# Forget gates computed with features on partitions, decay by running products, first loads split by row, light tiles in whole tiles

## The edit

The forget gates are computed transposed, with features on partitions and frames along the free axis: the weights stand and the activations move, 12 products for each block of rows as before. The reciprocal root of each frame is spread over the partitions by one product with ones. The decay of a key becomes a running product along the free axis (a scan on VectorE over the frames taken backwards, for which the host reverses the window's earlier frames), in place of logarithm, high and low parts, 40 products with the triangle or ones, and exponential; 32 turns on TensorE bring the scaled keys back to frames on partitions. The turns of the own rows' gates fall away. The lower bound is loaded as one column for each head instead of rows spread over 128 partitions, the triangle is not loaded, and the gain of the recurrence's norm is applied where its output is turned. The first piece's loads and splits go row by row, and in the first eight pieces the splits stand ahead of other work on ScalarE and VectorE. Light tiles come whole, in the numbers of a list, and the level products of the recurrence are placed by the planner's time instead of four pieces later.

```diff
 
+LIGHT_TILES = (6, 4, 5, 4, 4, 4, 3, 4, 5, 4, 5)
+
...
@@ -90,9 +93,9 @@
...
     rest = heavy[X_PARTS + 4:]
-    groups = len(rest) // 2 + 1
-    for i in range(groups):
-        order += light[i * len(light) // groups:(i + 1) * len(light) // groups] + rest[2 * i:2 * i + 2]
+    for i, n in enumerate(LIGHT_TILES):
+        first = sum(LIGHT_TILES[:i]) * CK // PK
+        order += light[first:first + n * CK // PK] + rest[2 * i:2 * i + 2]
     return order
...
@@ -259,39 +262,40 @@
...
     for i in range(X_PARTS):
-        at(max(i - 2, 0), ("squares", i))
-    at(5, ("round_ones",))
+        at(max(i - 1, 1), ("squares", i))
     at(6, ("mean", "win"))
     at(6, ("lower_bound",), act=1)
-    at(7, ("root", "win"))
+    at(7, ("root", "win"), ("spread_root",))
     for c in range(2):
         e = END["f", c]
         at(e, ("forget", c))
-        for t in range(TT + 1):
-            at(behind(e, max(3 * t - 2, 0)), ("forget_log", c, t), act=1)
+        for j in range(TT):
+            at(behind(e, 3 + 3 * j), ("forget_scan", c, j), act=-1)
+        at(behind(e, 14), ("own_kept", c))
         for t in range(TT):
-            at(behind(e, 17 + 3 * t), ("decay", c, t), pe=-1)
+            at(behind(e, 15 + 2 * t), ("keys_spread", c, t), pe=-1)
...
+    at(behind(e, 53), ("own_logs",))
+    at(behind(e, 54), ("queries",), pe=-1)
+    at(behind(e, 55), ("scan",), act=1)
     for n in range(NL + 1):
-        at(behind(e, 60 + 3 * n), ("level", n), pe=4)
+        first = behind(e, 56 + 3 * n)
+        at(first, ("level", n), pe=behind(e, 56 + 3 * n + 3) - first)
     at(END["i", 0], ("values", 0))
-    at(behind(e, 64 + 3 * NL), ("state", 0), pe=-1)
+    at(behind(e, 60 + 3 * NL), ("state", 0), pe=-1)
...
@@ -507,6 +509,12 @@
...
                 def x_part(i):
+                    if i == 0:
+
+                        for k in range(PK):
+                            sp.dma_start(x_raw[:, k], a["x_win"][:, k]).then_inc(S(f"x_first{k}"), 16)
+                            sp.dma_start(raw[0][:, k * N:(k + 1) * N], a["w_in"][FIRST_BLOCK["f"]][:, k * N:(k + 1) * N]).then_inc(S(f"w_first{k}"), 16)
+                        return
...
@@ -572,9 +577,9 @@
                 def bank_wait(b):
 
                     if b == ("f", 1):
-                        pe.wait_ge(S("forget_sig"), TT)
+                        pe.wait_ge(S("forget_scaled"), TT)
                     elif b == ("i", 0):
-                        pe.wait_ge(S("forget_sig"), 2 * TT)
+                        pe.wait_ge(S("forget_scaled"), 2 * TT)
...
@@ -620,6 +626,18 @@
...
+                    if p == 0:
+                        for k in range(PK):
+                            for half in range(2):
+                                if half == 0:
+                                    pe.wait_ge(S("h_split"), k + 1)
+                                pe.wait_ge((hi_ready, lo_ready)[half], 1) if k else pe.wait_ge(S(("first_hi", "first_lo")[half]), 1)
+                                w = (high[HI_PLACE[0]], low[0])[half][:, k * N:(k + 1) * N]
+                                for j in range(TT):
+                                    for x in range(2 - half):
+                                        last = pe.matmul(bank[j], w[:, j * P:(j + 1) * P], hl[:, k, :, x, :], start=k == half == x == 0, stop=False)
+                        last.then_inc(piece_done, 1)
+                        return
                     pe.wait_ge(hi_ready, SPLIT[p] + 1)
                     for half in range(2):
                         if half:
@@ -627,6 +645,12 @@
                         for k in range(k0, k0 + m):
                             f = slice((k - k0) * N, (k - k0 + 1) * N)
                             w = (high[HI_PLACE[SPLIT[p]]][:, f], low[n][:, col + (k - k0) * N:col + (k - k0 + 1) * N])[half]
+                            if b[0] == "f":
+                                for j in range(TT):
+                                    for x in range(2 - half):
+                                        last = pe.matmul(bank[j], w[:, j * P:(j + 1) * P], hl[:, k, :, x, :], start=p == FIRST[b] and half == 0 and k == 0 and x == 0,
+                                                         stop=p == END[b] and half == 1 and k == k0 + m - 1)
+                                continue
...
@@ -636,37 +660,29 @@
                 def mean(name):
                     if name == "win":
                         pe.wait_ge(S("sq_summed"), 1)
-                        pe.wait_ge(S("ones_ready"), 2)
+                        pe.wait_ge(S("ones_ready"), 1)
...
                         last.then_inc(S("sums_ready"), 1)
+                        pe.matmul(bank[6], ones[:, :].bitcast(F32), sq_sum[:, :], start=True, stop=True).then_inc(S("sums_spread"), 1)
...
-                def decay(c, t):
-                    pe.wait_ge(S("log_lo"), TT * (c + 1))
+                def keys_spread(c, t):
+                    pe.wait_ge(S("keys_scaled"), TT * (c + 1))
                     u = TT * c + t
                     if u >= 2:
-                        pe.wait_ge(S("decayed"), u - 1)
-                    for j in range(t, TT):
-                        rows = slice(0, OWN) if j == LAST else slice(0, P)
-                        lhs = (after if j == t else ones)[rows, :]
-                        for x, o in enumerate((log_hi, log_lo)):
-                            last = pe.matmul(bank[6 + t % 2], lhs, o[rows, j, :], start=j == t and x == 0, stop=j == LAST and x == 1)
-                    last.then_inc(S("decay_sum"), 1)
+                        pe.wait_ge(S("keys_in_rows"), u - 1)
+                    rows = lower if t == LAST else slice(0, P)
+                    for j in range(TT):
+                        last = pe.transpose(bank[6 + t % 2][rows, j * P:(j + 1) * P], forget_f[:, j, t * P:t * P + rows.stop], ident[:, :])
+                    last.then_inc(S("keys_turned_up"), 1)
...
@@ -694,7 +710,9 @@
                         pe.wait_ge(S("level_taken"), n - 1)
                     else:
 
-                        pe.wait_ge(S(("own_keys", "q_ready")[n]), 1)
+                        pe.wait_ge(S(("ob_ready", "q_ready")[n]), 1)
+                    if n == NL - 1:
+                        pe.wait_ge(S("own_keys"), 2)
                     for h in range(HEADS):
                         f = slice(h * OWN, (h + 1) * OWN)
...
@@ -832,18 +850,23 @@
...
+                def first_high():
+                    act.wait_ge(S("gains_in"), 16)
+                    for k in range(PK):
+                        act.wait_ge(S(f"x_first{k}"), 16)
+                        act.activation(hl[:, k, :, 0, :], x_raw[:, k, :].rearrange("p (t n) -> p t n", t=TT), ACT.Copy,
+                                       scale=gains[:, k:k + 1]).then_inc(S("h_hi"), 1)
+                        act.wait_ge(S(f"w_first{k}"), 16)
+                        f = slice(k * N, (k + 1) * N)
+                        act.activation(high[HI_PLACE[0]][:, f], raw[0][:, f], ACT.Copy).then_inc(hi_ready if k else S("first_hi"), 1)
...
+                def spread_root():
+                    act.wait_ge(S("rows_mean"), 1)
+                    act.activation(rows_log[:, :], rows_mean[:, :], ACT.Ln).then_inc(S("rows_log"), 1)
+                    act.wait_ge(S("rows_log"), 1)
+                    act.activation(rows_rstd[:, :], rows_log[:, :], ACT.Exp, scale=-0.5).then_inc(S("rows_rough"), 1)
...
@@ -883,34 +908,29 @@
                     act.activation(bound_in[:, 0], bound_in[:, 0], ACT.Sigmoid).then_inc(S("bound_open"), 1)
 
                 def forget(c):
-                    act.wait_ge(piece_done, END["f", c] + 1)
...
+                    for j in range(TT):
+                        act.wait_ge(S("forget_scaled"), TT * c + j + 1)
+                        act.activation(forget_f[:, j], forget_f[:, j], ACT.Sigmoid).then_inc(S("forget_sig"), 1)
+
+                def forget_scan(c, j):
+                    h = TT * c + j
+                    f = forget_f[:, j]
+                    act.wait_ge(S("bound_open"), 2)
+                    act.wait_ge(S("forget_sig"), h + 1)
+                    act.activation(f, f, ACT.Identity, scale=bound_in[:, 1, h:h + 1], bias=bound_in[:, 0, h:h + 1]).then_inc(S("forget_ready"), 1)
+
+                def own_logs():
+                    act.wait_ge(S("own_keys"), 2)
+                    act.activation(logf_t[:, :], logf_t[:, :], ACT.Ln).then_inc(S("own_logs"), 1)
+
+                def keys_spread(c, t):
+                    rows = lower if t == LAST else slice(0, P)
+                    act.wait_ge(S("keys_turned_up"), TT * c + t + 1)
+                    act.activation(keys[rows, t, c * N:(c + 1) * N], bank[6 + t % 2][rows, :], ACT.Copy, scale=-1.0).then_inc(S("keys_in_rows"), 1)
...
@@ -1063,18 +1083,23 @@
...
-                for q in SPLIT_BEHIND[-1]:
+                first_high()
+                for q in SPLIT_BEHIND[-1][1:]:
                     h_high(q)
                     split_high(q)
                 h_high(H_AHEAD - 1)
```

(134 more changed lines are left out.)

71 lines of the change are left out of this document (20 added, 51 removed).

## What the kernel has to compute

```python
def hgrn2_mixer(q, f_pre, i, g, lb, norm_g):
    f = lbf + (1.0 - lbf) * jax.nn.sigmoid(f_pre.astype(f32))
    log_f = jnp.log(f)
    k = 1.0 - f
    ...
    def step(S, inp):                 # one chunk of 64 frames
        qq, kk, vv, ll = inp
        b = jnp.cumsum(ll, axis=2)
        b_last = b[:, :, -1:, :]
        o_inter = jnp.einsum('bhtd,bhdv->bhtv', qq * jnp.exp(b), S)
        ...
        S_new = jnp.exp(b_last[:, :, 0, :])[..., None] * S + jnp.einsum(
            'bhsd,bhsv->bhdv', kk * jnp.exp(b_last - b), vv)
        return S_new, o_inter + o_intra
    ...
    o = o * lax.rsqrt(jnp.mean(o * o, axis=-1, keepdims=True) + EPS)
    o = o * norm_g.astype(f32).reshape(HG_HEADS, HG_DV)
    o = o.reshape(B, T, HG_VW) * jax.nn.silu(g.astype(f32))
```

## The kernel as it stood

| | |
|---|---|
| time, median of 3 runs | 881.8 us (881.42 to 882.7) |
| the profiled execution, its own time | 880.5 us |
| span of its slowest core | 879.0 us (cores 873.7 to 879.0) |
| TensorE busy | 735.5 us, 84% |
| VectorE, ScalarE busy | 257.2 us, 203.4 us |
| transfers | 278.17 MB, mean 316 GB/s |

### Profiler output for the unedited kernel

How to read it: one execution, slowest core, us unless ns; L and a number is a source line. 1 busy time by engine, 2 the same in 40 slices (tenths; PEclk the granted TensorE clock), 3 DMA queues, 4 the chain that set the end, 5 groups by cost and what they waited for, 6 DMA issues and landing times.

```text
span 879.0 us, 10373 instructions; the slowest of 8 cores (873.7 to 879.0 us)
## 1 busy us (share of the span) xinstructions
PE 735.5 (84%) x3408; PEld 372.3 (42%) x3408; DVE 257.2 (29%) x405; ACT 203.4 (23%) x305; POOL 0.2 (0%) x4
## 2 busy tenths in 40 slices
PE   8999999999999999899999996666667666666563
PEld 7766665565666765345566331112212111112111
DVE  4847220625253421437443311111011111000001
ACT  4755221622133211226342310000000010000001
POOL 0000000000000000000000000000000000000000
PEclk9999999999999999999999999999999999999998
DMA  8998878977899999999999999999999999999994
GB/s 266 338 307 279 275 253 274 299 251 239 288 299 329 339 344 345 296 346 342 347 341 330 341 350 340 328 346 346 345 325 344 346 347 320 344 349 342 323 346 152
DMA packets 40627, 278.17 MB, mean 316 GB/s; under 512 B 5185, under 2 KB 5633, under 8 KB 7873
## 3 DMA queue, kind: packets, MB, share of 16 engines
q1 hardware_dynamic: 39696, 274.59, 92.9%
q10 hardware_dynamic: 882, 2.92, 1.2%
HBM read 276.97 MB, written 0.52 MB: 316 GB/s over the span
## 4 chain that ended last, share of the span: by engine, by line
PE 55%; DMA 21%; SPq 18%; ACT 2%; issue 2%; DVE 1%; ACTq 0%; DVEq 0%
PE psum L632 26%; PE psum L620 22%; SPq L534 18%; DMA raw<-in_w_down 12%; DMA raw<-in_w_gate 4%; DMA raw<-in_w_up 4%; PE psum L668 1%; PE psum L678 1%; DMA raw<-in_w_in 1%; ACT high L842 1%; PE psum L701 1%; PE psum L767 0%; PE psum L765 0%; PE psum L774 0%; PE psum L750 0%
## 5 line engine op out<-in xcount | busy, mean ns | idle before, releaser
L620 PE MATMUL psum<-raw,hx 128*64 128x512 f32 x736 | 176.9, 601 | 72.2 <-DMA raw<-in_w_up 40.3
L632 PE MATMUL psum<-high,hl 128*128 128x512 f32 x544 | 134.2, 397 | 4.9 <-ACT high L842 4.7
L620 PEld LDWEIGHTS psum<-raw,hx 128*64 128x64 f32 x736 | 50.6, 136 | 186.0 <-issue 185.1
L620 PE MATMUL psum<-raw,act_op 128*64 128x512 f32 x352 | 86.7, 611 | 47.7 <-DMA raw<-in_w_down 47.7
L989 ACT ACTIVATE part<-psum 64x512 f32<-64x512 f32 x57 | 33.8, 592 | 398.4 <-PE psum L620 394.0
L632 PEld LDWEIGHTS psum<-high,hl 128*128 128x128 f32 x544 | 101.2, 190 | 35.5 <-issue 15.0
L620 PE MATMUL psum<-raw,own_op 128*64 128x512 f32 x448 | 102.4, 597 | 0.0
L1094 DVE TENSOR_TENSOR low<-raw,high 128x1024 fp32r<-128x1024 f32 x56 | 68.1, 1223 | 59.8 <-ACT high L842 58.1
L842 ACT ACTIVATE high<-raw 128x1024 fp32r<-128x1024 f32 x56 | 58.4, 1052 | 60.1 <-PE psum L632 50.7
L620 PEld LDWEIGHTS psum<-raw,act_op 128*64 128x64 f32 x352 | 25.3, 138 | 108.2 <-issue 108.1
L632 PE MATMUL psum<-low,hl 128*128 128x512 f32 x272 | 68.4, 390 | 0.3 <-DVE low L1094 0.3
(11 more groups left out here) (216 smaller groups left out, 484.3 us busy)
## 6 DMA issues: line engine op xcount, KB each, us to landing
raw<-in_w_in SPq DMA_DIRECT2D x75, 1024.0 KB, 11.1
raw<-in_w_gate SPq DMA_DIRECT2D x44, 1024.0 KB, 34.2
raw<-in_w_up SPq DMA_DIRECT2D x44, 1024.0 KB, 33.0
raw<-in_w_down SPq DMA_DIRECT2D x43, 1024.0 KB, 33.7
raw<-in_w_out SPq DMA_DIRECT2D x16, 1024.0 KB, 29.7
raw<-in_w_proj_b SPq DMA_DIRECT2D x8, 1024.0 KB, 14.6
raw<-in_w_proj_a SPq DMA_DIRECT2D x8, 1024.0 KB, 12.6
x_raw<-in_x_win SPq DMA_DIRECT2D x8, 512.0 KB, 14.6
```

Of the source, the lines that this page charges most:

```text
L620: last = pe.matmul(bank[BANK[b]][rows, :], own_operand(b, k), raw[n][:, f], start=k < 2, stop=k >= rows_of(b) - 2)
L632: last = pe.matmul(bank[o], stat_op, w, start=p == FIRST[b] and half == 0 and k == 0 and i == 0, stop=p == END[b] and half == 1 and k == k ...
```

## Forecast, written ahead of the run

TensorE was taken to bound the kernel until about 264 us, the transfers after. Gains of 4 (start), 4.6 (decay products) and 2 (placing) summed to about 10.6 us, so 871 us, range 863 to 879.

## Measured

Change in run time: -0.57%.

The changed kernel took 876.8 to 877.2 us against 881.8 us before: a ratio of 0.9943 (95% interval 0.9926 to 0.9961), or 5.0 us gained. The forecast was 871 us, 10.8 us gained. Only runs in the chip's fast state are compared: two of the changed kernel's thirteen executions (the other eleven took 898.7 to 925.7 us), and nine of ten of the kernel before.

A forecast was written before the change was run, and what follows sets the result against it.

The forecast's parts named there:

- What bounds the kernel: Whole kernel: TensorE is the limit until about 264 us, the transfers from 264 us to the end.
- The start: First pairs of rows: loads split by row and splits ahead of squares remove most of a 2.62 us wait; about 4 us.
- The decay products: TensorE before 264 us: 40 products (9.5 us) go, 32 key turns (4.0) and one product (0.9) come; net 4.6 us.
- The placing: TensorE before 264 us: placing the light tiles and the level products fills small gaps; 2 us gained.
- Each microsecond that TensorE gains brings the stream forward by about one: Before 264 us: TensorE's gains advance the stream of weights about one for one; work saved later is worth little.
- The rival: VectorE: each tile's scans and products hold it 2.8 us, delaying eight low halves; 22 us lost, 893 us; slower given 0.09.

## Looking back

### Why the forecast was half wrong

The forecast had 10.6 us gained on TensorE before 264 us (4 at the start, 4.6 from the decay products, 2 from the placing of light tiles and level products), passed on to the end one for one. The change gained 5.0 us. TensorE was 9.5 us ahead at the same work, so most of the gain came, though by luck: two terms were wrong in opposite ways. The passing on failed. The main cause is that the last level product and the first half of the state products now stand between the last two heavy pieces: the slots of the last one came free late, and the queue of transfers ran dry. Of the 5.6 us missing, 4.1 went that way (0.9943 against 0.9897 with the state products put back), 1.1 were less gain on TensorE (9.5 against 10.6), and 0.4 are not placed.

- **What bounds the kernel: right, but for the place where the limit changes.** Until the heavy pieces end, slots come free at TensorE's pace. Twenty more products at 50 us, which held TensorE for 4.6 us, cost 3.7 us in the end. The forecast let the transfers be the limit from 264 us on; in the changed kernel TensorE's order still set the release of slots up to 319 us, where the last heavy piece ends. From 352 to 530 us the share of the transfers is 1.00 in both kernels, at 333 and 340 GB/s before and 341 and 340 after, and the lead in weights moved hardly changes from there to the end. The Trainium skill's page "DMA: Bandwidth & Descriptors" (Specifications) gives some 358 GB/s as one core's share of the HBM; the trace agrees, as the rates at a full share lie a little below it, 346 GB/s from 264 to 286 us.
- **The start, forecast 4 us: this term was too large, 0.8 us were left.** It was to remove a wait of 2.62 us and a stretch at a lower clock at the third pair of rows. That came: the pair began at 21.21 us instead of 24.05, without a wait, and its 16 products took 3.79 us instead of 5.24, so 4.3 us were gained there. Then 1.7 us went again by the first light block (56.91 us instead of 59.46). The squares come one piece later now, TensorE waits 0.63 us for their sum, and two instructions for the product with ones follow, 0.56 us. Behind that block TensorE waits 0.56 us for a high half, and 1.73 us instead of 0.20 for VectorE's `q_sw`, and 1.7 us more are gone. The lines are of the changed kernel, then of the kernel before; the last line of each is the same piece, 0.8 us apart.

```profile
21.21 3.79 PE L651 MATMUL psum<-hl,high 128*128 128x512 f32 x16
...
71.97 1.17 PE L656 MATMUL psum<-high,hl 128*128 128x512 f32 x4 [1.73 <-DVE q_sw L1414]
...
80.43 1.07 PE L656 MATMUL psum<-high,hl 128*128 128x512 f32 x4
```

```profile
72.41 1.17 PE L632 MATMUL psum<-high,hl 128*128 128x512 f32 x4 [0.20 <-DVE q_sw L1372]
...
81.25 1.07 PE L632 MATMUL psum<-high,hl 128*128 128x512 f32 x4
```

- **The decay products, forecast 4.6 us net: this term was too small, 7.7 us.** The forecast took 9.5 us for the 40 products with the triangle or ones, less 4.0 for the 32 turns of the keys and 0.9 for the product with ones. Counted from the start of each group to the start of what follows, the 40 products held TensorE for 11.8 us; eight of them in a row went from 90.83 to 93.08 us, 0.28 us each, not 0.237. The 32 turns held it for 3.6 us; a set of four takes 0.59 us, from 86.58 to 87.17 us. The product with ones took 0.56 us, which the start above has already paid. The lines are of the kernel before, then of the changed one.

```profile
90.83 0.50 PE L668 MATMUL psum<-log_hi,after 128*128 128x512 f32 x1
...
93.08 1.08 PE L620 MATMUL psum<-raw,own_op 128*64 128x512 f32 x4
```

```profile
86.58 0.66 PE L684 MATMUL psum<-ident,forget_f 128*128 128x128 f32 x4
87.17 3.65 PE L626 MATMUL psum<-raw,own_op 128*64 128x512 f32 x16
```

- **The placing, forecast 2 us gained: this step failed, with the sign wrong.** On TensorE it gained nothing that can be seen: 0.8 us of the start, 11.8 - 3.6 = 8.2 of the decay and 0.55 of the own rows' turns that fell away make 9.6, and 9.5 were measured. And the new times put the last level product and the first half of the state products between the last two heavy pieces. That held the last heavy piece back by 7.3 us. The queue waited 12.6 us for it, ran dry, and the transfers' share fell to 0.83 between 308 and 330 us. With the first half of the state products alone put back behind that piece, the share was 1.00, and the kernel took 0.9897 of the time before instead of 0.9943, about 4 us less. The same two steps moved to this place in the old kernel cost it 5.2 us. Whole light tiles in place of an even deal made no difference (0.9943 and 0.9946).
- **"Each microsecond that TensorE gains brings the stream forward by about one": this failed at that one place.** A slot is released by one certain piece, not by the end of the work, and that piece was only 3.1 us ahead. The kernel before has the same wait in the same place, 7.1 us at its longest, with a share of 0.99, so the loads already issued lasted over it; over 12.6 us they did not. With the state products put back, TensorE was 348.17 - 338.62 = 9.6 us ahead at the same work and the kernel gained 9.1 us, nearly one for one.
- **The rival came in another place than it was told, and small.** It was that the scans would hold VectorE 2.8 us for a tile and delay the low halves, 22 us in all. The two scans and two products took 0.28 + 1.02 + 0.23 + 0.55 = 2.1 us for a tile, and TensorE waited for low halves for 0.3 us in all, as in the kernel before. But the scans and products of two tiles held VectorE from 66.79 to 71.04 us, ahead of `q_sw`, so this step came only 0.4 us earlier than before (71.04 instead of 71.48), while TensorE was 2 us ahead and waited 1.73 us for it. No run took the scans away, so that it was they, and not other work on VectorE, is read from the order of its steps. The lines are of the changed kernel: the longer scan in the groups by form (count, busy us, mean ns), the row of the waits (sum, times, longest), and VectorE's timeline.

```profile
L1230 DVE TENSOR_TENSOR_SCAN products<-forget_f,products,ones 128x384 f32<-128x384 f32 x8 | 8.1, 1018 | 0.9
```

```profile
PE psum L656 <- DVE low L1119: 0.3, 2, 0.2
```

```profile
70.57 0.55 DVE L1232 SCALAR_TENSOR_TENSOR forget_f<-forget_f,products 128x384 f32<-128x384 f32 x1
71.04 0.68 DVE L1414 TENSOR_TENSOR q_sw<-psum,part 64x512 f32<-64x512 f32 x1
```

### What to carry to other kernels

Where a stream of loads is held by slots, follow the release of each slot. Work that releases nothing that the queue waits for belongs behind the piece whose slots it does wait for, even when the sum of the work stays the same: here the order of 5 us of products decided over 4 to 5 us of time. When a change speeds up what feeds a full queue, look for the next place where the queue is thin, as a wait that was hidden before can show there. Read the forecast's lead at the end of each stage, not only where the work is saved.

### What the runs showed of the hardware that was not expected

The first product began at 9.00 us though its operands were ready by 6.75 us (the high half, at 6.12 + 0.63), because the warm-up, 48 matmul instructions, held TensorE for 7.78 us, until about 9 us. So the loads split by row gave the first product 1.3 us, and of these 0.1 us were left at the second pair (15.69 us instead of 15.83), which waited 0.96 us for its high half. The third pair's gain came from its splits: its high half, at 22.87 us before, had stood behind the next pair's activations and 2.94 us of squares, and came at 17.14 us now. The lines are of the changed kernel's timeline, then of the kernel before's:

```profile
1.47 7.78 PE L840 MATMUL psum<-stage 128*128 128x128 f32 x48 [1.47 <-DVE stage L1122]
...
6.12 0.63 ACT L867 ACTIVATE high<-raw 128x512 fp32r<-128x512 f32 x1 [0.66 <-DMA raw<-in_w_in]
...
9.00 2.09 PE L638 MATMUL psum<-hl,high 128*128 128x512 f32 x8
...
17.14 1.07 ACT L857 ACTIVATE high<-raw 128x1024 fp32r<-128x1024 f32 x1 [0.43 <-DMA raw<-in_w_in]
```

```profile
20.02 2.94 ACT L866 ACTIVATE x_raw<-x_raw 128x1024 f32<-128x1024 f32 x3
22.87 1.04 ACT L842 ACTIVATE high<-raw 128x1024 fp32r<-128x1024 f32 x1
```

The profile of the changed kernel has a granted clock of 0.81 from 352 to 440 us, between the levels of 1.2 and 2.4 GHz, after TensorE had been busy almost without a gap. The kernel with the state products put back had 1.00 there:

```profile
352.00:440.00 88.00, 88.00 (x355) 39.37 (x351) 38.89 (x66) 28.73 (x53) 0.00 (x0) 0.81 1.00 341
```

```profile
352.00:440.00 88.00, 86.27 (x413) 42.90 (x410) 43.26 (x77) 33.55 (x62) 0.00 (x0) 1.00 1.00 334
```

The transfers moved no less at the lower clock, 341 against 334 GB/s, and the hole lies ahead of it, at a clock of 1.00: the clock is not what cost the 5 us here. The run with the even deal bears this out: its cores 0 and 3 had 0.81 and 0.98 in this stretch, and spans of 876.3 and 876.2 us. The Trainium skill's page "TensorE: Matmul & The Clock Gate" (Part 1) tells of a peak-current limiter that takes a whole die to 13/16 of the clock once three of its cores run dense matmuls. 0.81 is that share, and all eight cores of the changed kernel's profiled execution had it in this stretch. With the even deal, though, cores 0 and 1 had 0.81 while cores 2 and 3 of the same die had 1.00 and 0.98, so there it did not hold for the whole die. No run here tested its cause.
